# Transposing x before its norm is known, and moving the norms of the attention heads behind later products

## The diff under test

The tiles of x are transposed as they land, without scaling. The PSUM layout follows: a bank holds 256 tokens of two channel blocks, and HH and HL are written in 16 cuts of 256 columns in place of 8 of 512. The row sums of squares go on beside this; the inverse norms come out of one pair of activations for all tiles. For the projections that come out transposed, a matmul of ones with the identity times the inverse norms puts them along the free axis of every partition (RSB), and the evictions of sq (now on VectorE), sk, dq and dk multiply by it; sv and dv take a scale by partition. The loads at the start are reordered: the first unit's weights come before x, the identity and the gain have small loads of their own, and the other constants come later. In the stick breaking, a unit of dq or dk is scaled out of its bank at once, so that the next unit waits for that copy and no longer for the norm, and the norms' sums stand in other places of TensorE's list. Declarations of semaphores are left out of the diff.

```diff
@@ -163,6 +163,7 @@
     xn = B1[:, :].rearrange("p (t n) -> p t n", t=4)
     junk, JX = TMP[:, 0:1024], TMP[:, 1024:2048]
+    RSB, RSD = MORE[:, 0:512], MORE[:, 512:1024]
     OHB = TMP[0:32, 3072:3712]
@@ -173,6 +174,8 @@
     SK_BANKS, DV_BANKS = (4, 5, 6, 3), (4, 5, 6, 3)
     UH, UL = ([again(f"{n}{k}", [128, 1024], "ring", SLOT * 3 + 2048 * k + a) for k in range(2)] for n, a in (("UH", 0), ("UL", 1024)))
+    CUTS = [(c, 0) for c in range(6)] + [(0, 1), (6, 0), (1, 1), (7, 0)] + [(c, 1) for c in range(2, 8)]
+    LAST_CUT = [CUTS.index((c, 1)) + 1 for c in range(8)]
     NORM = [ring[:, 0, 1280:1792], LW[:, 0:512]]
@@ -307,6 +310,9 @@
+    def x_turned(c, s):
+        return P[4 * s + c % 4][:, 256 * (c // 4):256 * (c // 4) + 256]
+
     items, I_PROJ, I_ADA = [], [], {}
...
@@ -516,11 +523,13 @@
             e.dma_start(to, items[i]).then_inc(slot_in[where[i]], 16)
+        e.dma_start(slot_at(0, 0, 1024), items[0][:, 0:1024]).then_inc(unit0_in, 16)
         for t in range(4):
             e.dma_start(X[:, t, :], I["x"][0, 128 * t:128 * t + 128, :]).then_inc(x_in[t], 16)
-        e.dma_start(slot_at(0, 0, 1024), items[0][:, 0:1024]).then_inc(unit0_in, 16)
-        e.dma_start(PRM[:, 0:N_PARAM], I["PRM"]).then_inc(prm_in, 16)
         e.dma_start(slot_at(0, 1024, 4096), items[0][:, 1024:4096]).then_inc(slot_in[where[0]], 16)
+        e.dma_start(PRM[:, 8:N_PARAM], I["PRM"][:, 8:N_PARAM]).then_inc(prm_in, 16)
+        e.dma_start(CST[:, 128:C_END], I["CST"][:, 128:C_END]).then_inc(cst_in, 16)
+        e.dma_start(OHB, I["OHB"]).then_inc(ohb_in, 16)
         for i in range(1, 4):
@@ -601,7 +610,6 @@
     def gpsimd(e):
-        e.wait_ge(xT_mm, 8)
         e.memset(INIT[:, :, 0], NOBODY).then_inc(zero_set, 1)
@@ -681,15 +689,12 @@
     def tensor(e):
-        e.wait_ge(cst_in, 16)
+        e.wait_ge(id_in, 16)
         for k in range(4):
-            if k == 2:
-                e.wait_ge(xn_act, 1)
-            else:
-                e.wait_ge(xn_dve, (1, 2, 0, 3)[k])
-            for c in range(8):
-                t = e.transpose(P[c][:, 128 * k:128 * k + 128], xn[:, k, 128 * c:128 * c + 128], ident)
-                if k == 3:
+            e.wait_ge(x_in[k], 16)
+            for c in (0, 4, 1, 5, 2, 6, 3, 7):
+                t = e.transpose(x_turned(c, k // 2)[:, 128 * (k % 2):128 * (k % 2) + 128], X[:, k, 128 * c:128 * c + 128], ident)
+                if k % 2:
                     t.then_inc(xT_mm, 1)
@@ -716,6 +721,8 @@
             if kind < 2:
                 hi, lo = (w.rearrange("p (c n) -> p c n", c=8) for w in (hi, lo))
+                if n == 4:
+                    e.wait_ge(rsb_set, 1)
                 if n == 6:
@@ -723,7 +730,7 @@
                 for c in range(8):
                     if n == 0:
-                        e.wait_ge(hT_lo, c + 1)
+                        e.wait_ge(hT_lo, LAST_CUT[c])
                     if c == 5 and n - 1 in ADA_AT:
@@ -733,6 +740,10 @@
                     mm(e, P[6][0:4, :], RB, OHB[:, 0:512], True, True)
                     mm(e, P[7][0:4, 0:128], RB, OHB[:, 512:640], True, True).then_inc(brow_mm, 1)
+                if n == 1:
+                    e.wait_ge(cst_in, 16)
+                    e.wait_ge(rsd_set, 1)
+                    mm(e, P[4], ones, RSD, True, True).then_inc(rsb_mm, 1)
             else:
@@ -771,7 +782,7 @@
             hi, lo = (w[n % 2][:, :].rearrange("p (c n) -> p c n", c=8) for w in (UH, UL))
             if j:
-                e.wait_ge(dqk_out, j)
+                e.wait_ge(dqs_out, j)
             e.wait_ge(proj_lo, n + 1)
@@ -780,8 +791,8 @@
         def head_norm(j):
-            if j >= 2 and j % 2 == 0:
-                e.wait_ge(sb_oT, j // 2)
+            if j % 2:
+                e.wait_ge(sb_oT, min(j // 2 + 1, 3))
             if j == 0:
@@ -811,7 +822,7 @@
         def pair_rows(m):
-            e.wait_ge(dn_act, 6 * m + 5)
+            e.wait_ge(dn_act, 6 * m + 2 if m < 3 else 23)
             if m:
@@ -835,18 +846,18 @@
         for m in range(4):
             if m:
-                pair_scores(m, (2,), (0, 1))
-                head_norm(2 * m - 1)
-                pair_scores(m, (1, 0), (0, 1))
+                pair_scores(m, (2, 1, 0), (0, 1))
                 pair_rows(m - 1)
             else:
                 pair_scores(0, (2, 1, 0), (0,))
                 e.wait_ge(dv_out, 4)
                 pair_scores(0, (2, 1, 0), (1,))
             projection(2 * m)
+            if m:
+                head_norm(2 * m - 1)
             sums_below(2 * m)
+            sums_below(2 * m + 1)
             head_norm(2 * m)
-            sums_below(2 * m + 1)
             projection(2 * m + 1)
@@ -1439,23 +1450,15 @@
-        e.dma_start(CST[:, :], I["CST"]).then_inc(cst_in, 16)
-        e.dma_start(OHB, I["OHB"]).then_inc(ohb_in, 16)
+        e.dma_start(CST[:, 0:128], I["CST"][:, 0:128]).then_inc(id_in, 16)
+        e.dma_start(PRM[:, 0:8], I["PRM"][:, 0:8]).then_inc(g_in, 16)
         ln_exp_table()
         e.wait_ge(eps_set, 1)
-        for t in range(4):
-            if t % 2:
-                e.wait_ge(x_sq, t // 2 + 1)
-            else:
-                e.wait_ge(x_in[t], 16)
-                e.activation(junk, X[:, t, :], ACT.Square, accum_out=ss[:, t:t + 1]).then_inc(xs_act, 1)
-                e.wait_ge(xs_act, t // 2 + 1)
-            ln(rs[:, t:t + 1], ss[:, t:t + 1], 1024).then_inc(x_rstd, 1)
-            e.wait_ge(x_rstd, 2 * t + 1)
-            rsqrt(rs[:, t:t + 1]).then_inc(x_rstd, 1)
-            if t == 2:
-                e.wait_ge(x_rstd, 6)
-                e.activation(xn[:, 2, :], X[:, 2, :], ACT.Identity, scale=rs[:, 2:3]).then_inc(xn_act, 1)
+        def row_square(t):
+            e.wait_ge(x_in[t], 16)
+            if t >= 2:
+                e.wait_ge(xs_act, t - 1)
+            e.activation(junk, X[:, t, :], ACT.Square, accum_out=ss[:, t:t + 1]).then_inc(xs_act, 1)
@@ -1471,10 +1474,13 @@
         proj_high(0)
-        e.wait_ge(prm_in, 16)
-        for c in range(8):
-            e.wait_ge(xT_mm, c + 1)
-            e.activation(HH[:, c, :], P[c], ACT.Identity, scale=g_attn[:, c:c + 1]).then_inc(hT_hi, 1)
+        row_square(0)
+        e.wait_ge(g_in, 16)
+        for c, s in CUTS:
+            e.wait_ge(xT_mm, 8 * s + 2 * (c % 4) + 2)
+            if c >= 4:
+                e.wait_ge(hT_lo, CUTS.index((c - 4, s)) + 1)
+            e.activation(HH[:, c, 256 * s:256 * s + 256], x_turned(c, s), ACT.Identity, scale=g_attn[:, c:c + 1]).then_inc(hT_hi, 1)
         for n in range(16):
@@ -1483,13 +1489,20 @@
                 e.activation(ce, cc, ACT.Exp, scale=-1.0).then_inc(cs_exp, 1)
             proj_high(n + 1)
-            if 1 <= n <= 4:
-                e.wait_ge(proj_mm, n)
-                e.activation(sq[:, n - 1, :], P[n - 1], ACT.Copy, scale=0.125).then_inc(sq_out, 1)
+            if n == 0:
+                row_square(2)
+                e.wait_ge(xs_act, 2)
+                e.wait_ge(x_sq, 2)
+                ln(rs, ss, 1024).then_inc(x_rstd, 1)
+                e.wait_ge(x_rstd, 1)
+                rsqrt(rs).then_inc(x_rstd, 1)
+            if n == 1:
+                e.wait_ge(rsb_mm, 1)
+                e.activation(RSB, P[4], ACT.Copy).then_inc(rsb_set, 1)
             if n == 12:
                 e.wait_ge(proj_mm, 12)
                 for k in range(4):
-                    e.activation(sv[:, k, :], P[k], ACT.Copy).then_inc(sv_out, 1)
+                    e.activation(sv[:, k, :], P[k], ACT.Copy, scale=rs[:, k:k + 1]).then_inc(sv_out, 1)
@@ -1516,8 +1529,8 @@
             else:
                 e.wait_ge(proj_lo, 16)
-            e.wait_ge(proj_mm, 17 + j)
-            e.activation(NORM[0], P[6], ACT.Square).then_inc(dn_act, 1)
+            e.wait_ge(dqs_out, j + 1)
+            e.activation(NORM[0], (dq, dk)[j // 4][:, j % 4, :], ACT.Square).then_inc(dn_act, 1)
@@ -1529,24 +1542,24 @@
         for m in range(4):
             a, b = 2 * m, 2 * m + 1
+            logs(a, 2)
             if m:
                 head_square(a - 1)
-            logs(a, 2)
-            if m:
-                head_rsqrt(a - 1)
             logs(a, 1)
             logs(a, 0)
             proj_high(17 + a)
             logs(b, 2)
             logs(b, 1)
+            if m:
+                head_rsqrt(a - 1)
+            logs(b, 0)
+            for g in (2, 1, 0):
+                exps(a, g)
             head_square(a)
-            logs(b, 0)
-            exps(a, 2)
+            exps(b, 2)
+            exps(b, 1)
             head_rsqrt(a)
-            exps(a, 1)
-            exps(a, 0)
-            for g in (2, 1, 0):
-                exps(b, g)
+            exps(b, 0)
             if m < 3:
@@ -2026,14 +2039,12 @@
         e.memset(epsc, EPS).then_inc(eps_set, 1)
-        for t, ks in ((1, (0, 1)), (3, (3,))):
+
+        def row_square(t):
             e.wait_ge(x_in[t], 16)
             if t == 3:
                 e.wait_ge(x_sq, 1)
```

(53 more changed lines are left out.)

## The program it belongs to

```python
def rms_norm(x, g):
    xf = x.astype(jnp.float32)
    y = xf * lax.rsqrt(jnp.mean(xf * xf, axis=-1, keepdims=True) + EPS)
    return (y * g.astype(jnp.float32)).astype(x.dtype)
...
        h = rms_norm(x, g_attn[l])
        proj = h @ w_in[l]
        dq, dk, dv, sq, sk, sv = jnp.split(proj, cut, axis=-1)
...
        dq = rms_norm(dq, qn_g[l])
        dk = rms_norm(dk, kn_g[l])
...
        o_da = diff_attention(dq[0], dq[1], dk[0], dk[1], dv, rel_bias, lam)
...
        o_sb = stick_breaking(to_heads(sq), to_heads(sk), to_heads(sv))
```

## Baseline

| | |
|---|---|
| time, median of 3 runs | 1419.49 us (1419.29 to 1422.22) |
| profiled execution, its own time | 1421.82 us |
| its span in the trace | 1420.1 us |
| PE busy | 1372.9 us (97%) |
| DVE busy | 617.7 us (43%) |
| ACT busy | 441.7 us (31%) |
| PE in the chain that ended last | 87% |
| DMA in that chain | 6% |
| granted TensorE clock, mean | 0.997 of full speed |

### Profiler output for the unedited kernel

The page is one execution under the profiler, slowest core; times in us unless marked ns, Lnnn a source line. Parts: engine busy times, 40 slices in busy tenths (PEclk is TensorE's granted clock), DMA queues, the critical chain, the costliest instruction groups (busy, mean ns, idle before and its releaser), DMA issues.

```text
span 1420.1 us, 16272 instructions
## 1 busy us (share of the span) xinstructions
PE 1372.9 (97%) x6572; PEld 872.7 (61%) x6572; DVE 617.7 (43%) x1107; ACT 441.7 (31%) x751; POOL 60.4 (4%) x113
## 2 busy tenths in 40 slices
PE   6999999799999999999999899999999999999998
PEld 5777675476443344334333475655688888888886
DVE  5225556735443344333343475487443322233234
ACT  4124776622100110110200263476443222223232
POOL 0001120000210010000000001000000000000000
PEclk9999999999999999999999999999999999999999
DMA  8541118529999999999999822000151322313001
GB/s 354 217 176 60 60 60 328 235 86 387 353 424 424 422 425 425 425 424 424 423 424 426 322 78 111 30 1 1 60 237 60 119 72 107 119 60 119 30 1 60
DMA packets 32900, 304.13 MB, mean 214 GB/s; under 512 B 6139, under 2 KB 6331, under 8 KB 11064
## 3 DMA queue, kind: packets, MB, share of 16 engines
q1 hardware_dynamic: 30120, 298.69, 51.8%
q0 software_dynamic: 2272, 3.53, 0.7%
q10 hardware_dynamic: 432, 0.85, 0.2%
HBM read 302.62 MB, written 4.26 MB: 216 GB/s over the span
## 4 chain that ended last, share of the span: by engine, by line
PE 87%; DMA 6%; DVE 4%; ACT 1%; issue 1%; POOL 0%; DVEq 0%; SPq 0%; ACTq 0%
PE ps L58 82%; DMA ring<-in_w 6%; PE ps L1322 2%; PE ps L995 1%; PE ps L1039 1%; DVE LL L2022 1%; DVE TMP L2110 1%; DMA X<-in_x 0%; DVE LH L2113 0%; DVE UL L2022 0%; PE ps L691 0%; POOL TMP L609 0%; PE ps L711 0%; PE ps L910 0%; PE ps L956 0%
## 5 line engine op out<-in xcount | busy, mean ns | idle before, releaser
L58 PE MATMUL ps<-XH,WH 128*128 128x512 f32 (+1 forms) x384 | 143.3, 373 | 1.1 <-DVE XL L2022 0.7
L58 PE MATMUL ps<-XL,WH 128*128 128x512 f32 (+1 forms) x384 | 142.6, 371 | 0.0
L58 PE MATMUL ps<-XH,WL 128*128 128x512 f32 (+1 forms) x384 | 142.6, 371 | 0.0
L58 PE MATMUL ps<-ring,B 128*64 128x512 f32 (+3 forms) x592 | 138.9, 588 | 1.3 <-DMA ring<-in_w 1.2
L58 PE MATMUL ps<-B 128*64 128x512 f32 (+5 forms) x408 | 102.9, 555 | 1.0 <-DMA B<-in_w 0.6
L1681 ACT ACTIVATE TMP<-ps,MISC 64x512 f32<-64x512 f32 x28 | 19.2, 684 | 263.2 <-PE ps L58 263.2
L2377 DVE TENSOR_TENSOR X<-ps,X 128x512 f32<-128x512 f32 x112 | 69.5, 683 | 54.4 <-PE ps L58 53.1
L58 PEld LDWEIGHTS ps<-ring,B 128*64 128x64 f32 (+1 forms) x592 | 41.5, 137 | 71.2 <-issue 66.1
L1904 ACT ACTIVATE WH<-ring 128x2048 fp32r<-128x2048 f32 x23 | 44.1, 1918 | 129.0 <-PE ps L58 129.0
L2022 DVE TENSOR_TENSOR WL<-ring,WH 128x2048 fp32r<-128x2048 f32 x23 | 52.7, 2292 | 71.3 <-ACT WH L1904 71.3
L58 PEld LDWEIGHTS ps<-XH,WH 128*128 128x128 f32 x384 | 72.3, 188 | 15.1 <-DVE XL L2022 1.9
(11 more groups left out here) (372 smaller groups left out, 2452.5 us busy)
## 6 DMA issues: line engine op xcount, KB each, us to landing
ring<-in_w SPq DMA_DIRECT2D x52, 2048.0 KB, 31.0
B<-in_w SPq DMA_DIRECT2D x28, 2048.0 KB, 28.1
ring<-in_w_ada SPq DMA_DIRECT2D x12, 2048.0 KB, 10.8
MORE<-in_w SPq DMA_DIRECT2D x10, 2048.0 KB
ring<-in_w_gu SPq DMA_DIRECT2D x7, 2048.0 KB
ring<-in_w_in SPq DMA_DIRECT2D x6, 2048.0 KB
TO<-in_w SPq DMA_DIRECT2D x6, 2048.0 KB, 18.9
ring<-in_w_down SPq DMA_DIRECT2D x4, 2048.0 KB
```

The source lines that it names most:

```text
L58: return e.matmul(o, l, r, start=first, stop=last, skip_group_check=True)
```

## Expected

The prediction took TensorE as the bound where the change acts, except at the very start, where it idles until x is ready. A net 3.3 us there plus 0.5 us in the stick breaking gave 1415.7 us, range 1413.2 to 1418.6.

## Timing with the edit

The edit hardly moved the run time (+0.3%).

The kernel became slower: 1424.81 us (median of 8 runs, 1423.44 to 1428.13) against 1420.40 us before (8 runs, 1418.75 to 1422.22), a ratio of 1.003 with a 95% interval of 1.0019 to 1.0041, or 2.7 to 5.8 us. The profiled execution took 1424.69 us, its span is 1423.0 us.

What follows compares the result with a forecast made beforehand.

Steps and rivals of the forecast that it cites:

- The start: Before the first projection: x's tiles transposed as they land, first projection near 12.6 us, 4.8 us earlier; net gain 3.3 us.
- one extra matmul: At the start, counted against the gain: one more float32 matmul of 512 columns on TensorE, about 1.0 us.
- later work meets TensorE sooner: After the start, counted against the gain: later constants, lambda chain and modulation's first product meet TensorE sooner, perhaps 0.5 us.
- such a shift passes through the experts' loads to the end: After the start: what follows, expert loads too, is gated by consumption, so the shift should reach the end.
- The stick breaking: In the attention's pairs of heads: next to nothing expected, as TensorE is busy 21.65 of 22 us; 0.5 us gain counted.
- only change places: In the stick breaking: the norms' matmuls on TensorE merely move, while VectorE gets 0.7 us more work per unit.
- The way to a slower kernel that was named: Stick breaking: extra VectorE copies delay splits 1.5 us or more in four pairs, start's gain lost, about 1422.5 us; slower 0.07.

## Review

### Why the prediction was wrong

It forecast 1415.7 us, faster, by two terms: a start that is 3.3 us shorter, and a stick breaking (the attention whose pairs of heads share TensorE with the units of dq and dk) that gains 0.5 us. The first was right; the second had the wrong sign and a tenth of the size.

**The start: right, its exact size by luck.** The forecast was a first projection near 12.6 us, 4.8 us earlier than before, less 1.0 us for one extra matmul and perhaps 0.5 us where later work meets TensorE sooner. It came at 13.13 us, 4.31 us earlier; the matmul took 1.02 us, and the way from the first projection to the end of the projections grew by 0.98 us, from 96.90 to 97.88 us, so the 0.5 us never came. The two misses of 0.5 us cancel: at the end of the projections the kernel was 3.3 us ahead (111.01 for 114.34 us). With the start alone changed the kernel took 1418.48 us against 1421.77 us, a ratio of 0.9972 (0.9961 to 0.9983). The claim that such a shift passes through the experts' loads to the end held too.

**The stick breaking: the step that failed.** The prediction said that the norms' matmuls "only change places" and that the stretch "should give next to nothing", because TensorE was busy for 21.65 of 22 us and waited only 1.0 us on the split logs. Both numbers were right for the kernel before; the inference was not. A busy share of 98% says that the order in place left no wait, not that another order leaves none. From the last turn of modulation rows before the stick breaking to the first behind it, the kernel took 110.61 us before and 116.47 us after: **the moved norms cost 5.86 us in that stretch, and this is the main cause of the slower kernel.** Of this, 4.17 us were lost in the second to the fourth pair of heads, 1.08 us in the first and 0.58 us behind the last. With the norms moved alone, the start left as it was, the same stretch took 116.31 us and the kernel 1427.62 us against 1421.77 us, a ratio of 1.0048 (1.0034 to 1.0061). 5.85 us lost less 3.3 us gained leaves 2.6 us; the profiled executions are 2.9 us apart, and the medians 4.4 us (interval 2.7 to 5.8 us). What the medians show beyond the sum was not traced; the median of the kernel before, too, differed by 1.4 us between two sets of runs (1420.40 and 1421.77 us).

**How it is lost.** TensorE gets no more work of weight; it waits. Its waits in the stretch rose from 1.3 to 7.1 us: those on the low parts of the split logs from 1.0 to 4.6 us, and a wait of 2.0 us on squares of units of dq and dk is new. Most of it goes back to the place of an operation in an engine's own list:

- ScalarE forms the inverse root of a unit's norm ahead of the pair's last logarithm. It needs a norm's sum that TensorE now does only behind the pair's first projection unit, so in the trace ScalarE's last logarithm started at 180.21 us, behind an inverse root that began at 178.96 us after 0.98 us of idling. That is 7.94 us behind the unit's first product (172.27 us), for 6.32 us before (174.34 and 180.66 us), when only a square stood ahead of the logarithm. With the inverse root put behind the logarithm, the longest wait on the split logs fell from 1.4 to 0.9 us and the stretch by 1.58 us (one execution); with a square put later too, by 2.01 us in all (one execution).
- VectorE wrote the normed product of the unit before ahead of the copy of the pair's first unit out of its bank, 0.69 us that the square and then TensorE waited for. With the two exchanged, the wait on the squares fell from 2.0 to 0.5 us and the stretch by 2.11 us (one execution).

With all three operations (the inverse root, the square and the copy) put elsewhere, the second to the fourth pair took 72.28 us, for 72.20 us before and 76.37 us in the change.

The Trainium skill, "TensorE: Matmul & The Clock Gate", section "Architectural detail: the array is 16× 32×32, not 1× 128×128", says that ScalarE's and VectorE's queues are strictly first in, first out. The traces agree: an operation whose input was long ready stood behind one that still waited, and exchanging the two gave the time back.

**The way to a slower kernel that was named: near the right size by the wrong means.** The prediction's rival was that the extra VectorE copies delay the splits by 1.5 us or more in each of four pairs. (Its price of 1422.5 us is near to 1419.49 us and those 6 us less the start's 3.3 us; with the gain lost, as it says, it would be 1425.5 us.) The longest wait did grow to 1.4 us, in three pairs, but in the pair traced here no copy delays a split: one runs at 167.71 us, with VectorE idle for 1.85 us behind it, the other at 185.1 us, behind the last split. With all eight copies kept and only three operations put elsewhere, 4.10 of the 5.86 us came back, and the kernel took 1419.45 us against 1421.39 us (0.9991, 0.9982 to 1.0001). The copies did cost something elsewhere: the one that stood behind the normed product held up a square, and the last unit's square, which before read the bank itself, now waits for its copy, and TensorE for 0.54 us. Before the change TensorE already waited 0.3 us for VectorE's splits in each of three pairs, so the splits had no slack at all; that line should have been read as a warning for every operation put ahead of them, on any engine, and the chance of slower (0.07) was far too low.

**What stays open.** 1.76 us of the 5.86 us remain with the three operations put elsewhere: 1.07 us in the first pair, 0.58 us behind the last, where the copy's 0.54 us is, and 0.1 us between. In the first pair TensorE now waits 0.5 us on the split logs, where it did not wait before. That it reaches the last split there sooner, since the norm's sum of 1.02 us that stood between the two heads' sums now stands behind them, is likely from the lists but was not tried.

### What to carry to other kernels

An engine that is 98% busy and feeds on the chain of another is balanced, not safe: before moving an operation in such a loop, write down for each engine what its next operations wait for, and see that none that waits long stands ahead of one that the loop needs soon. Here ScalarE's inverse root ahead of a logarithm cost 1.6 us and VectorE's product ahead of a copy 2.1 us. Two changes in one edit should be timed apart: the start alone gained 3.3 us, and the other half took 5.9 us from it. And for a difference of 0.3%, one stretch between two fixed instructions in the traces, which repeated here to within 0.25 us, tells the parts apart better than the time does.

### What the runs showed of the hardware

The granted clock of TensorE fell in the differential attention in five of the eight traces, and not in the other three. In the kernel after, two stretches of 4 us read (bounds and length, busy time and count of PE, PEld, DVE, ACT and POOL, the granted clock, the DMA share, GB/s):

```profile
260.00:264.00 4.00, 1.94 (x18) 1.28 (x20) 3.43 (x13) 3.95 (x12) 0.00 (x0) 1.00 0.98 418
264.00:268.00 4.00, 4.00 (x21) 0.97 (x22) 2.00 (x11) 0.18 (x3) 0.00 (x0) 0.57 0.46 190
```

TensorE was busy for 1.94 of 4 us, and in the next stretch the mean granted clock was 0.57, which is most of the stretch at 1.2 GHz and the rest at 2.4; from 268 us on it was 1.00 again. The way from the first turn in the attention to the experts' products took 120.66 us before, 120.81 us after, and 120.82, 120.80 and 119.86 us in three of the other kernels, all with the fall; it took 119.17 us with the start alone changed, and 119.21 and 119.18 us in the two kernels that differ from the change in one place, all with the clock at 1.00 from 216 to 352 us. So some 1.6 us of a single execution go with it, half of the gain of the start; the comparisons above rest on several runs or on a stretch that ends ahead of it.

The start moves as well: with the same start, the first projection began at 12.32, 12.48, 13.13, 13.23, 13.36 and 13.46 us in six profiled executions, and with the old start at 16.56 and 17.44 us. Little of that is the landing of x, on which the transposes began at 6.28 to 6.55 us in the six. The 32 transposes took 5.28 to 6.47 us, with TensorE busy all along: from 10 to 11 us it did 11 instructions in the two earliest executions and 6 or 7 in the others. The granted clock reads 1.00 in all of them, and why the pace differs is not shown.
